# Where the softmax probabilities are divided: VectorE or ScalarE, in a two-layer transformer kernel

## The chip, the cores and the metric

One core of a Trainium2 chip runs the whole kernel. The metric is device time in microseconds (us), the median of a few runs. The core has five engines with a queue each: TensorE (PE; its weight loads are shown as PEld), VectorE (DVE), ScalarE (ACT), GpSimd (POOL) and SyncE (SP, which issues the loads from HBM). An engine runs its queue strictly in the order of the program; engines wait for each other by semaphores.

## The reference, cut to what matters

Two layers, each a feed-forward block, a mixer and a second feed-forward block, over 256 tokens of width 1024 in float32. In the mixer sit three attention branches: eight heads of width 64 (called moba, causal), eight heads of width 64 with a decay added to the scores (fox, causal), and four heads of width 128 over a memory of 256 tokens (mem).

```python
logits = einsum('bhqd,bhkd->bhqk', q, k) * scale (+ decay, + causal mask)
p = softmax(logits, axis=-1)
o = einsum('bhqk,bhkd->bhqd', p, v)
```

The softmax is computed as exp(logit - row maximum), a row sum, and a division of the row by that sum. The change is about the division.

## The kernel before

**Weights.** TensorE multiplies in a rounded float32 format, so each weight is split into a rounded part and a remainder. Weights come in *steps* of 1 MB; a step is two *units* of 128x1024. For each unit ScalarE writes the rounded part (`hi`, L1010), then VectorE writes the remainder (`lo`, L1408), then TensorE runs 8 matmuls on the rounded part (L939) and 4 on the remainder (L944). A ring holds four units: ScalarE may round unit n only when TensorE is done with unit n-4, so both engines work up to two steps ahead of TensorE. In the programs of ScalarE and VectorE the queue of step s therefore holds the two units of step s+2.

**The mixer's order.** The mixer is a list of 50 steps (`MIX`). On each of the three engines a step is: tasks in slot START, first unit of step s+2, tasks MIDDLE, second unit, tasks EARLY, the step's own evacuation of PSUM (`serve`), tasks END. On TensorE, MIDDLE lies between a step's two units and END behind them. A table (`_plan`, L167 to L181) puts the stages of attention into these slots. Attention runs in six *head groups*: 0 and 1 are mem, 2 and 3 moba, 4 and 5 fox; groups 2 to 5 have four heads each, 0 and 1 two. One group goes through:

- `scores`: TensorE's products (L800; L805 for mem), VectorE adds mask or decay and takes the row maximum. The products wait, through `attended`, until VectorE has split the output of the group before (L1698).
- `exps`, ScalarE, START: Exp with the maximum as bias and the row sum in an accumulator, in place in the tile `probs`. For groups 2 to 5 these are eight ACTIVATEs (four of 128x128, four of 128x256; L1176), for groups 0 and 1 four of 128x256 (L1183). Each is followed by a read of the accumulator.
- `share`, VectorE, START of the same step: a reciprocal of the row sums (L1685) and the multiplication in place (L1689 in two instructions, 128x512 and 128x1024; L1692 in one of 128x1024 for mem). The last one increments `probs_ready`.
- groups 2 to 5: `probsT`, 12 transposes by TensorE into PSUM (L816), copied out by ScalarE (L1190) and VectorE (L1680). Groups 0 and 1: GpSimd separates the halves of the words (L1347), SyncE issues a transposing DMA, GpSimd merges (L1351). The first thing either path waits for is `probs_ready`.
- `values`: TensorE's products with the values (L835, L838; L844 for mem), split by ScalarE (L1197) and VectorE (L1698).

Where `exps` and `share` of each group stand, and the transposes: group 2 in the second half of block gate (3,0), with the transposes at the end of the next step y (3,0); group 3 in the first half of gate (3,1), transposes at the end of its second half; group 4 in the second half of gate (0,0), transposes at the end of y (0,0); group 5 in y (0,1), transposes between the two units of the next step. Groups 0 and 1 stand in the first half of qa and in y (1,1).

A block's results lie in one of two pairs of PSUM banks. TensorE begins a block only when the block two before has been taken out of its banks (L867 and below). For a gate block that is the Tanh on ScalarE in `serve` (L1227); the block that follows gate (3,0) by two is kc.

Of the kernel before, what the change touches and what calls it, by code (L numbers as in the profile page):

```python
# [30 lines left out]
ACT = mybir.ActivationFunctionType  # L31
ALU = mybir.AluOpType
AX = mybir.AxisListType

P = 128
DEPTH, SEQ, DM, DFF = 2, 256, 1024, 2816
NT = SEQ // P
# [97 lines left out]
START, MIDDLE, EARLY, END = range(4)  # L135
# [3 lines left out]
def _plan(stage, arg, step, pe=END, act=END, dve=END):  # L139
    for engine, slot in (("PE", pe), ("ACT", act), ("DVE", dve)):  # L140
        TASKS.setdefault((engine, step, slot), []).append((stage, arg))
# [24 lines left out]
for g, scores, exps, turned, summed in [  # L166
    (0, _step_of("y", (1, 0)), _step_of("qa"), None, _step_of("gate", (1, 1), 1)),  # L167
    (1, _step_of("gate", (1, 1), 1), _step_of("y", (1, 1)), None, _step_of("qc")),
    (2, _step_of("gate", (3, 0)), _step_of("gate", (3, 0), 1), _step_of("y", (3, 0)), _step_of("kc")),
    (3, _step_of("kc", None, 1), _step_of("gate", (3, 1)), _step_of("gate", (3, 1), 1), _step_of("y", (3, 1))),  # L170
    (4, _step_of("gate", (0, 0)), _step_of("gate", (0, 0), 1), _step_of("y", (0, 0)), _step_of("gate", (0, 1))),
    (5, _step_of("gate", (0, 1), 1), _step_of("y", (0, 1)), _step_of("gate", (2, 0)), _step_of("gate", (2, 0), 1)),
]:
    _plan("scores", g, scores, pe=END if g == 1 else MIDDLE, dve=END if g == 1 else START)
    _plan("exps", g, exps, act=START)
    _plan("share", g, exps, dve=START)
    if g not in BY_DMA:
        _plan("probsT", g, turned, pe=MIDDLE if g == 5 else END, act=START if g == 5 else EARLY, dve=START if g == 5 else EARLY)
    _plan("values", g, summed, pe=MIDDLE if g == 5 else END, act=START if g == 5 else EARLY,
          dve=START if g in (1, 5) else EARLY)  # L180
# [7 lines left out]
MEM, MOBA, FOX = range(3)  # L188
# [13 lines left out]
def build(nc, x_d, mem_d, w1i_d, w1o_d, win_d, wkv_d, pmix_d, wbr_d, wout_d, w2i_d, w2o_d,  # L202
          gains_d, pos_d, const_d, freq_d, out_d):
    ctx = ExitStack()
    with ctx:
# [32 lines left out]
        den = sb("den", [P, 2, 8])  # L238
        rden = sb("rden", [P, 8])
# [16 lines left out]
        probs = sb("probs", [P, 1536])  # L256
# [30 lines left out]
        def tally(name, per_layer, credit=0):  # L287
            return Tally(ctx.enter_context(nc.semaphore(name)), per_layer, credit)
# [58 lines left out]
        rows_merged = tally("rows_merged", 4)  # L347
        scores_ready = tally("scores_ready", 6)
        max_ready = tally("max_ready", 6)
        probs_ready = tally("probs_ready", 6)  # L350
        planes_ready = tally("planes_ready", len(BY_DMA))
        planes_turned = tally("planes_turned", 16 * len(BY_DMA))
# [643 lines left out]
        def _(act):  # L996
# [151 lines left out]
            def task(L, stage, arg):  # L1148
                if stage == "norm":
                    norm_hi(L, 4)  # L1150
                elif stage == "mk":

                    act.wait_ge(taken_act.sem, taken_act.at(L, release("mk")))
                    for t in range(NT):
                        act.activation(mk_squares[:, t, :], kmem[:, t, :], ACT.Square).then_inc(squares.sem, 1)
                elif stage == "qkT":
                    if arg == MEM:
                        act.wait_ge(qkT_ps.sem, qkT_ps.at(L, 1))
                        for b in range(2):
                            last = act.activation(qkT_buf[:, MEM % 2, 0, 2 * b:2 * b + 2, :],  # L1160
                                                  bank[4 + b][:, :].rearrange("p (c t) -> p c t", c=2), ACT.Copy,
                                                  scale=gain(L, HEAD_AT + 2))
                    else:
                        act.wait_ge(rows_merged.sem, rows_merged.at(L, QC_ROWS + 1))
                        columns = qkT_buf[:, FOX % 2, 0]
                        last = act.activation(columns, columns, ACT.Copy, scale=gain(L, HEAD_AT))
                    last.then_inc(qT_ready[arg].sem, 1)
                elif stage == "exps":

                    act.wait_ge(max_ready.sem, max_ready.at(L, arg + 1))  # L1170
                    if arg // 2 != MEM:
                        for i in range(4):
                            for t in range(NT):
                                at = 768 * (i // 2) + (i % 2) * P if t == 0 else 768 * (i // 2) + SEQ + (i % 2) * SEQ
                                p = probs[:, at:at + (t + 1) * P]
                                last = act.activation(p, p, ACT.Exp, bias=nmx[:, 4 * t + i:4 * t + i + 1], scale=HD ** -0.5,  # L1176
                                                      accum_out=den[:, arg % 2, 4 * t + i:4 * t + i + 1])
                    else:
                        if arg:
                            act.wait_ge(planes_ready.sem, planes_ready.at(L, arg))  # L1180
                        for i in range(2):
                            for t in range(NT):
                                last = act.activation(probs[:, t * 512 + i * SEQ:t * 512 + (i + 1) * SEQ],  # L1183
                                                      bank[4 + t][:, i * SEQ:(i + 1) * SEQ], ACT.Exp,
                                                      bias=nmx[:, 2 * t + i:2 * t + i + 1], scale=MHD ** -0.5,
                                                      accum_out=den[:, arg % 2, 2 * t + i:2 * t + i + 1])
                    last.then_inc(exp_done.sem, 1)
                elif stage == "probsT":
                    act.wait_ge(pT_ps.sem, pT_ps.at(L, BY_PE.index(arg) + 1))
                    act.activation(pT[:, 0, :], bank[4][:, :], ACT.Copy).then_inc(pT_act.sem, 1)  # L1190
                elif stage == "pooled":
                    for i in range(2):
                        act.wait_ge(pooled_ready.sem, pooled_ready.at(L, i + 1))
                        act.activation(brT[1][0][:, i::2, :], sums_of[i][:, i::2, :], ACT.Copy).then_inc(split_hi.sem, 1)
                elif stage == "values":
                    act.wait_ge(pv_ready.sem, pv_ready.at(L, arg + 1))
                    act.activation(attended_parts(arg)[0], bank[7][:, :].rearrange("p (c t) -> p c t", c=2), ACT.Copy)\  # L1197
                        .then_inc(split_hi.sem, 1)
                elif stage == "forget":

                    act.wait_ge(fna_ready.sem, fna_ready.at(L, 1))
                    act.activation(fe, fna, ACT.Exp).then_inc(fe_done.sem, 1)
                    act.wait_ge(fe_done.sem, fe_done.at(L, 1))
                    act.activation(fl, fe, ACT.Ln, bias=1.0).then_inc(fl_done.sem, 1)
                elif stage == "zT":
                    split(L, f"z{arg}")
# [188 lines left out]
        def _(dve):  # L1395
            links = [0]

            def link(ins):

                links[0] += 1  # L1400
                ins.then_inc(vlink, 1)
                dve.wait_ge(vlink, links[0])
# [207 lines left out]
            def scored(t):  # L1610

                at = SEQ * t
                return probs[:, :].rearrange("p (odd n) -> p odd n", odd=2)[:, :, at:at + SEQ * (t + 1)].rearrange("p odd (j k) -> p odd j k", j=2)

            def task(L, stage, arg):
                if stage == "norm":
                    norm_lo(L, 4)
                elif stage == "mk":
                    dve.wait_ge(squares.sem, squares.at(L, 2))
                    head_factors(L, mk_squares, MH)  # L1620
                    for t in range(NT):
                        rows = kmem[:, t, :].rearrange("p (h d) -> p h d", h=MH)
                        last = dve.tensor_tensor(rows, rows, rs[:, t * MH:(t + 1) * MH, None].to_broadcast([P, MH, MHD]), ALU.mult)
                    last.then_inc(norm_mk.sem, 1)
                elif stage == "qkT":
# [5 lines left out]
                    else:  # L1631
                        job, at = (KMEM_ROWS, 3) if arg == MEM else (KC_ROWS, 1)
# [49 lines left out]
                elif stage == "share":  # L1682
                    dve.wait_ge(exp_done.sem, exp_done.at(L, arg + 1))
                    n = 4 if arg // 2 == MEM else 8
                    link(dve.reciprocal(rden[:, 0:n], den[:, arg % 2, 0:n]))  # L1685
                    if arg // 2 != MEM:
                        for t in range(NT):
                            shares = rden[:, 4 * t:4 * t + 4].rearrange("p (odd j) -> p odd j", odd=2)[:, :, :, None].to_broadcast([P, 2, 2, (t + 1) * P])
                            last = dve.tensor_tensor(scored(t), scored(t), shares, ALU.mult)  # L1689
                    else:  # L1690
                        rows_of = probs[:, 0:1024].rearrange("p (h k) -> p h k", h=4)
                        last = dve.tensor_tensor(rows_of, rows_of, rden[:, 0:4, None].to_broadcast([P, 4, SEQ]), ALU.mult)  # L1692
                    last.then_inc(probs_ready.sem, 1)
                elif stage == "values":
                    at = 2 * SPLITS.index(f"o{arg // 2}") + arg % 2
                    dve.wait_ge(split_hi.sem, split_hi.at(L, at + 1))
# [234 lines left out]
```

## Time and profile before

| what | us |
|---|---|
| median of 3 runs | 1334.81 (1334.45 to 1334.81) |
| the profiled execution's own time | 1334.76 |
| its span, first to last instruction | 1332.8 |
| TensorE busy | 1323.6 |
| VectorE busy | 931.3 |
| ScalarE busy | 681.2 |

Matmuls are pipelined and overlap, so a busy time of a single matmul is longer than the distance to the next; what counts is when a group of matmuls starts and whether the engine waited ahead of it. The granted clock of TensorE was 1.00 over the span. A row of a timeline gives the start, the duration, the engine, the line, the operation, output and input, how many instructions are merged in it, and in brackets how long the engine was idle ahead of it and what ended that.

### The profile page before, as it was taken

To read this page: it belongs to the slowest core of one execution; us is meant where nothing else is said; L and a number is where in the kernel's file an instruction comes from. 1 tells how busy PE (TensorE), PEld (TensorE's weight loads), DVE (VectorE), ACT (ScalarE), POOL (GpSimd) and SP (SyncE) were. 2 spreads that over 40 slices of the span, in tenths; PEclk is the share of its full clock that TensorE was granted. 3 is DMA by queue.
4 is the path that set the end of the run, shared out by engine and by line. 5 is a ranking of instruction groups with operands and counts; after the bars stand their busy time and mean duration, and the time that the engine had idled before them with its cause. 6 is when DMAs were issued, how large, how long until landed. Compare 5 with 4: busy or idle time off the path is not lost.

```text
span 1332.8 us, 15823 instructions
## 1 busy us (share of the span) xinstructions
PE 1323.6 (99%) x6140; PEld 1093.0 (82%) x6140; DVE 931.3 (70%) x1182; ACT 681.2 (51%) x952; POOL 259.2 (19%) x256
## 2 busy tenths in 40 slices
PE   9999999999999999999999999999999999999999
PEld 7888888888878888888888888888887888888887
DVE  6666678789887675665475664887999876665653
ACT  5444455554655455444455444556545545545442
POOL 0324402043110002323003240020521000023220
PEclk9999999999999999999999999999999999999999
DMA  9877665567554547767557775645665645477671
GB/s 317 253 218 222 184 232 183 190 196 247 174 176 156 189 140 253 212 216 213 189 192 219 217 228 196 200 154 186 195 221 173 205 158 190 156 227 224 214 213 63
DMA packets 192810, 266.34 MB, mean 200 GB/s; under 512 B 81616, under 2 KB 91360, under 8 KB 192736
## 3 DMA queue, kind: packets, MB, share of 16 engines
q1 hardware_dynamic: 191552, 262.10, 62.8%
q0 software_dynamic: 896, 3.16, 0.7%
q8 instruction: 49, 0.80, 0.3%
q14 instruction: 25, 0.20, 0.0%
q10 hardware_dynamic: 288, 0.07, 0.0%
HBM read 245.37 MB, written 1.06 MB: 185 GB/s over the span
## 4 chain that ended last, share of the span: by engine, by line
PE 93%; DVE 5%; ACT 1%; issue 0%; DMA 0%; SPq 0%; ACTq 0%; DVEq 0%
PE psum L679 24%; PE psum L706 21%; PE psum L939 20%; PE psum L687 12%; PE psum L944 10%; DVE ring_lo L1408 1%; PE psum L897 1%; PE psum L816 1%; PE psum L800 1%; DVE probs L1689 1%; PE psum L835 1%; PE psum L901 1%; DVE qk L1788 1%; PE psum L805 1%; DVE hss L1735 1%
## 5 line engine op out<-in xcount | busy, mean ns | idle before, releaser
L1408 DVE TENSOR_TENSOR ring_lo<-raw,ring_hi 128x1024 fp32r<-128x1024 f32 x459 | 592.3, 1305 | 320.3 <-ACT ring_hi L1010 318.6
L1010 ACT ACTIVATE ring_hi<-raw 128x1024 fp32r<-128x1024 f32 x463 | 481.3, 1048 | 569.0 <-PE psum L687 235.3
L679 PE MATMUL psum<-ring_hi,hT 128*128 128x512 f32 x1408 | 348.0, 389 | 1.4 <-DVE ring_hi L1848 1.4
L679 PEld LDWEIGHTS psum<-ring_hi,hT 128*128 128x128 f32 x1408 | 264.1, 188 | 56.4 <-DVE ring_hi L1848 1.6
L939 PE MATMUL psum<-ring_hi,hT 128*128 128x512 f32 x960 | 240.6, 393 | 0.0
L939 PEld LDWEIGHTS psum<-ring_hi,hT 128*128 128x128 f32 x960 | 178.1, 188 | 38.3 <-ACT ring_hi L1010 0.7
L687 PE MATMUL psum<-ring_lo,hT 128*128 128x512 f32 x704 | 188.4, 389 | 0.0
L1310 POOL COPY planes<-gate 128x1024 uint16<-128x1024 uint16 (+1 forms) x48 | 67.9, 1444 | 532.4 <-DVE gate L1482 532.4
L687 PEld LDWEIGHTS psum<-ring_lo,hT 128*128 128x128 f32 x704 | 131.9, 188 | 27.2
L944 PE MATMUL psum<-ring_lo,hT 128*128 128x512 f32 x480 | 128.6, 390 | 0.5 <-DVE ring_lo L1408 0.5
L706 PE MATMUL psum<-ring_hi,act_hi 128*128 128x512 f32 x352 | 110.4, 389 | 0.0
L706 PE MATMUL psum<-ring_hi,act_lo 128*128 128x512 f32 x352 | 110.3, 389 | 0.0
L1320 POOL COPY prodT<-planes_T 128x512 uint16<-128x512 uint16 (+1 forms) x96 | 88.1, 984 | 106.3 <-DMA planes_T<-planes 106.3
L944 PEld LDWEIGHTS psum<-ring_lo,hT 128*128 128x128 f32 x480 | 89.9, 188 | 20.0 <-DVE ring_lo L1408 1.3
L706 PE MATMUL psum<-ring_lo,act_hi 128*128 128x512 f32 x352 | 98.6, 389 | 0.0
L706 PEld LDWEIGHTS psum<-ring_lo,act_hi 128*128 128x128 f32 x352 | 66.1, 188 | 13.7
L706 PEld LDWEIGHTS psum<-ring_hi,act_hi 128*128 128x128 f32 x352 | 66.1, 188 | 13.7
L706 PEld LDWEIGHTS psum<-ring_hi,act_lo 128*128 128x128 f32 x352 | 66.1, 188 | 13.7
L939 PE MATMUL psum<-ring_hi,brT_hi 128*128 128x512 f32 x128 | 50.8, 397 | 0.0
L939 PE MATMUL psum<-ring_hi,brT_lo 128*128 128x512 f32 x128 | 49.9, 390 | 0.0
L1365 POOL COPY qkT<-prodT 128x512 uint16<-128x512 uint16 x32 | 34.1, 1130 | 66.0 <-DMA prodT<-pool_in 57.2
L944 PE MATMUL psum<-ring_lo,brT_hi 128*128 128x512 f32 x128 | 34.2, 389 | 0.0
(193 smaller groups left out, 1150.5 us busy)
## 6 DMA issues: line engine op xcount, KB each, us to landing
raw<-in_w_ffn_in SPq DMA_DIRECT2D x78, 1024.0 KB, 5.3
raw<-in_w_in SPq DMA_DIRECT2D x64, 1024.0 KB, 5.3
raw<-in_w_ffn_out SPq DMA_DIRECT2D x44, 1024.0 KB, 5.0
raw<-in_w_branch SPq DMA_DIRECT2D x16, 1024.0 KB, 5.2
raw<-in_w_ffn_in SPq DMA_DIRECT2D x19, 512.0 KB, 4.9
raw<-in_w_mem_kv SPq DMA_DIRECT2D x8, 1024.0 KB, 5.1
raw<-in_w_out SPq DMA_DIRECT2D x8, 1024.0 KB, 5.0
forget<-negc_rows POOLq DMA_DIRECT2D x2, 1024.0 KB, 7.3
```

The costliest lines, as they stand in the source:

```text
L679: pe.matmul(outs[t][:, :], hT[part][:, kc, t * P:(t + 1) * P], w[0][:, kc - first, :], start=kc == 0 and part == 0, stop=False)
L687: mm = pe.matmul(outs[t][:, :], hT[0][:, kc, t * P:(t + 1) * P], w[1][:, kc - first, :], start=False, stop=kc == KC - 1)
L706: mm = pe.matmul(bank[4 + 2 * t + half][:, :], a[ap], w[wp][:, half * 512:(half + 1) * 512], start=first and u == 0 and (ap, wp) == (0, 0) ...
L800: mm = pe.matmul(out, buf[rows_of, 0, c0 + j, t * P:(t + 1) * P], buf[rows_of, 1, c0 + j, 0:(t + 1) * P], start=True, stop=True)
L805: mm = pe.matmul(bank[4 + t][:, j * SEQ:(j + 1) * SEQ], buf[:, 0, c0 + j, t * P:(t + 1) * P], buf[:, 1, c0 + j, :], start=True, stop=True)
L939: pe.matmul(outs[t], acts[part][:, kc, t * P:(t + 1) * P], w[0][:, kc - first, :], start=kc == 0 and part == 0, stop=False)
L944: mm = pe.matmul(outs[t], acts[0][:, kc, t * P:(t + 1) * P], w[1][:, kc - first, :], start=False, stop=kc == nk - 1)
L1010: act.activation(unit_out(0, step, k), view, ACT.Copy).then_inc(hi_done.sem, 1)
L1310: last = pool.tensor_copy(planes[:, h * NT * n:(h + 1) * NT * n].rearrange("p (t c) -> p t c", t=NT), halves_of(prod[:, :, 0:n])[:, h])
L1320: last = pool.tensor_copy(words[:, h, t], part)
L1365: last = pool.tensor_copy(words[:, h, t], parts[:, h, t])
L1408: dve.tensor_tensor(unit_out(1, step, k), view, unit_out(0, step, k).bitcast(F32), ALU.subtract)\
```

## The change

ScalarE now divides. VectorE makes the reciprocals alone and signals them with a new semaphore `rden_ready`; ScalarE waits for it and multiplies by them with Copy and a per-row scale, one ACTIVATE for each piece that has a row sum of its own: eight in groups 2 to 5 (four of 128x128, four of 128x256), four of 128x256 in groups 0 and 1, in place in `probs`. `probs_ready` moves to the last of them. In ScalarE's queue the stage stands in slot MIDDLE of the step of `exps`, which is behind the rounding of the first unit and ahead of the rounding of the second.

```diff
-    _plan("share", g, exps, dve=START)
+    _plan("share", g, exps, act=MIDDLE, dve=START)
...
+        rden_ready = tally("rden_ready", 6)
...  ScalarE, task()
+                elif stage == "share":
+                    act.wait_ge(rden_ready.sem, rden_ready.at(L, arg + 1))
+                    if arg // 2 != MEM:
+                        for i in range(4):
+                            for t in range(NT):
+                                at = 768 * (i // 2) + (i % 2) * P if t == 0 else 768 * (i // 2) + SEQ + (i % 2) * SEQ
+                                p = probs[:, at:at + (t + 1) * P]
+                                last = act.activation(p, p, ACT.Copy, scale=rden[:, 4 * t + i:4 * t + i + 1])
+                    else:
+                        for i in range(4):
+                            p = probs[:, i * SEQ:(i + 1) * SEQ]
+                            last = act.activation(p, p, ACT.Copy, scale=rden[:, i:i + 1])
+                    last.then_inc(probs_ready.sem, 1)
...  VectorE, task()
                 elif stage == "share":
                     dve.wait_ge(exp_done.sem, exp_done.at(L, arg + 1))
                     n = 4 if arg // 2 == MEM else 8
-                    link(dve.reciprocal(rden[:, 0:n], den[:, arg % 2, 0:n]))
-                    if arg // 2 != MEM:
-                        for t in range(NT):
-                            shares = rden[:, 4 * t:4 * t + 4].rearrange("p (odd j) -> p odd j", odd=2)[:, :, :, None].to_broadcast([P, 2, 2, (t + 1) * P])
-                            last = dve.tensor_tensor(scored(t), scored(t), shares, ALU.mult)
-                    else:
-                        rows_of = probs[:, 0:1024].rearrange("p (h k) -> p h k", h=4)
-                        last = dve.tensor_tensor(rows_of, rows_of, rden[:, 0:4, None].to_broadcast([P, 4, SEQ]), ALU.mult)
-                    last.then_inc(probs_ready.sem, 1)
+                    dve.reciprocal(rden[:, 0:n], den[:, arg % 2, 0:n]).then_inc(rden_ready.sem, 1)
```

## Rows read from the trace of the kernel before

**Rows 1.** The page's first part: busy us, share of the span, instructions.
```profile
PE 1323.6 (99%) x6140; PEld 1093.0 (82%) x6140; DVE 931.3 (70%) x1182; ACT 681.2 (51%) x952; POOL 259.2 (19%) x256
```

**Rows 2.** Waits over the span: who waited for whom, us in total, times, longest.
```profile
PE psum L816 <- DVE probs L1689: 1.8, 3, 0.8
...
PE psum L800 <- issue: 1.0, 1, 1.0
...
PEld psum L844 <- POOL pT L1351: 0.3, 1, 0.3
```

**Rows 3.** Groups by line and shape, span: busy us, mean ns, idle before.
```profile
L1176 ACT ACTIVATE probs<-probs,nmx 128x256 f32<-128x256 f32 x32 | 15.9, 498 | 0.0
L1176 ACT ACTIVATE probs<-probs,nmx 128x128 f32<-128x128 f32 x32 | 12.5, 392 | 5.4 <-DVE nmx L1658 5.4
...
L1689 DVE TENSOR_TENSOR probs<-probs,rden 128x1024 f32<-128x1024 f32 x8 | 11.4, 1427 | 0.0
L1692 DVE TENSOR_TENSOR probs<-probs,rden 128x1024 f32<-128x1024 f32 x4 | 5.3, 1314 | 0.1
```

**Rows 4.** ScalarE's timeline, first feed-forward block: eight Copies with a per-row scale.
```profile
169.89 3.31 ACT L1047 ACTIVATE memhT_hi<-memN,gains 128x256 fp32r<-128x256 f32 x8 [1.84 <-POOL memN L1335]
```

**Rows 5.** Timeline of four engines, layer 0, head group 2, exps to next scores.
```profile
338.65 1.99 ACT L1010 ACTIVATE ring_hi<-raw 128x1024 fp32r<-128x1024 f32 x2
340.55 1.06 ACT L1227 ACTIVATE gate<-psum 128x512 f32<-128x512 f32 x2
...
339.01 1.83 DVE L1689 TENSOR_TENSOR probs<-probs,rden 128x512 f32<-128x512 f32 x2
340.76 4.63 DVE L1408 TENSOR_TENSOR ring_lo<-raw,ring_hi 128x1024 fp32r<-128x1024 f32 x4
351.35 0.68 DVE L1698 TENSOR_TENSOR brT_lo<-psum,brT_hi 128x512 fp32r<-128x512 f32 x1
...
340.90 1.53 PE L816 MATMUL psum<-const,probs 128*128 128x128 f32 x12
342.18 2.09 PE L939 MATMUL psum<-ring_hi,hT 128*128 128x512 f32 x8
352.24 1.58 PE L800 MATMUL psum<-qkT 64*128 64x128 f32 x16
...
344.98 3.08 POOL L1365 COPY qkT<-prodT 128x512 uint16<-128x512 uint16 x4 [11.59 <-DMA prodT<-pool_in]
```

**Rows 6.** Busy time by stretch: its length, then each engine's, clock, DMA.
```profile
340.80:352.00 11.20, 11.20 (x66) 8.86 (x64) 11.16 (x14) 5.90 (x8) 3.08 (x4) 1.00 0.92 276
```

**Rows 7.** The same place in layer 1, timeline of TensorE, GpSimd and VectorE.
```profile
1001.87 1.53 PE L816 MATMUL psum<-const,probs 128*128 128x128 f32 x12 [0.24 <-DVE probs L1689]
1014.21 1.58 PE L800 MATMUL psum<-qkT 64*128 64x128 f32 x16 [0.95 <-issue]
...
1007.40 3.23 POOL L1365 COPY qkT<-prodT 128x512 uint16<-128x512 uint16 x4 [13.04 <-DMA prodT<-pool_in]
...
1008.78 2.34 DVE L1779 TENSOR_TENSOR z<-z,gate 128x512 f32<-128x512 f32 x2
```

**Rows 8.** Layer 0, head group 3: roundings behind exps, VectorE's division, TensorE's transposes.
```profile
362.29 2.00 ACT L1010 ACTIVATE ring_hi<-raw 128x1024 fp32r<-128x1024 f32 x2
...
364.92 3.48 DVE L1689 TENSOR_TENSOR probs<-probs,rden 128x512 f32<-128x512 f32 x2
...
368.45 1.53 PE L816 MATMUL psum<-const,probs 128*128 128x128 f32 x12 [0.81 <-DVE probs L1689]
```

**Rows 9.** Layer 0, head groups 4 and 5: roundings behind exps, and transposes.
```profile
399.75 2.03 ACT L1010 ACTIVATE ring_hi<-raw 128x1024 fp32r<-128x1024 f32 x2
427.21 2.00 ACT L1010 ACTIVATE ring_hi<-raw 128x1024 fp32r<-128x1024 f32 x2
...
405.90 1.47 PE L816 MATMUL psum<-const,probs 128*128 128x128 f32 x12
429.69 1.47 PE L816 MATMUL psum<-const,probs 128*128 128x128 f32 x12
```

## The prediction

> **What bounds the kernel now.** I read the page first: TensorE is busy 1323.6 of 1332.8 us, VectorE 931.3, ScalarE 681.2 [rows 1]. The reader should see that a microsecond of VectorE is worth nothing by itself; time can only be won where TensorE stands still, and only lost by making it stand still. So the list of waits came second. In the whole span TensorE waits for VectorE's division (L1689) three times, 1.8 us together, and once 1.0 us ahead of the scores' products L800 [rows 2]. That L800 wait is behind `attended`, so behind VectorE's L1698. Third came the timelines around each head group's division, in both layers, since the queues there say who is late and by how much. The same places of the two layers are alike, and I show layer 0 except where they differ.
>
> In head group 2 exps end when the next rounding starts, 338.65. VectorE divides from 339.01 to 340.84; TensorE starts the transposes at 340.90, straight behind its matmuls, and kc's products at 342.18 [rows 5]. So the division ends just in time. In layer 1 it is 0.24 us late [rows 7]. In head group 3 VectorE comes late to the division and takes 3.48 us, and TensorE waits 0.81 [rows 8]; layer 1 has the same picture and a like wait. In group 4 exps end at 399.75 and the transposes start at 405.90, over 6 us later. In group 5 exps end at 427.21 and the transposes start at 429.69, with 2.48 us between [rows 9]; layer 1 repeats both within 0.1 us.
>
> **What is removed.** VectorE loses the multiplications: 1.83 us in a group of four heads where nothing disturbs it [rows 5], 3.48 in group 3 [rows 8], 1.31 in a mem group [rows 3]. Its reciprocal stays.
>
> **What is added.** ScalarE gets eight Copies with a per-row scale. The trace has this operation at 128x256 from SBUF to SBUF: eight in 3.31 us [rows 4]. One alone lasts 0.50, which is also the length of an Exp of that shape, 0.498 [rows 3]; so the next starts (3.31 - 0.50) / 7 = 0.40 after it. A 128x128 piece is shorter by 0.498 - 0.392 = 0.106 [rows 3], so 0.295. From the first start to the last end: 4 x 0.295 + 3 x 0.40 + 0.50 = 2.88 us, and the engine is free for the next after 2.78. Bound from above: the spacing of exps themselves, whose accumulator reads add 0.10 each, gives 3.5. Bound from below: 2.4 if a short piece cost only half of a long one. I take 2.88, since L1047 is the same operation and three quarters of the price rest on it. A mem group has four long pieces: 3 x 0.40 + 0.50 = 1.70. The new waits between ScalarE and VectorE cost about 0.05 each way, as TensorE starts 0.06 behind VectorE's end in [rows 5].
>
> The Trainium skill, "ScalarE: Activation LUTs", Rules for kernel authors, says that multiplications belong on VectorE rather than ScalarE. The rows of this case agree, 2.88 against 1.83. The same skill's "SBUF — State Buffer", Who interferes with whom, says that a VectorE operation with two SBUF inputs contends with GpSimd's reads while ScalarE never waits for anyone. The 3.48 of group 3 against 1.83 fits that; by it the division on ScalarE keeps its 2.88 there too, and if it did not, group 3 would give no gain and the sum would be 1.2 us higher.
>
> **What it is queued behind.** ScalarE must first round a unit: 1.99 us for two, 0.93 until the next can start [rows 5]. So `probs_ready` comes 0.93 + 2.88 = 3.81 after the end of exps instead of 2.19 (338.65 to 340.84).
>
> *Head group 2.* The division runs from 339.58 to 342.46, the transposes start at 342.5 instead of 340.90: 1.6 us later in both layers (1003.5 instead of 1001.87). Then something else is late: behind the division ScalarE still rounds the second unit and only then makes the Tanh that empties gate (3,0)'s banks, which kc needs. Before, the Tanh ran 340.55 to 341.61, ahead of kc's 342.18. Now the rounding takes 342.36 to 343.4 and the Tanh 343.3 to 344.35; kc starts at 344.4, not at 342.5 + 1.28. That is +2.2 us on TensorE.
>
> VectorE is late next. It works without a gap from 340.80 to 352.00 [rows 6] until its L1698 ends at 352.03, and TensorE's L800 starts 0.2 later [rows 5]. Its relief does not carry through: its second remainder waits for the rounding that ends at 343.4, where it began at 340.76 + 1.15 = 341.9 before (+1.5). Its third waits for a rounding that stands behind the Tanh and ends at 344.25 + 1.05 = 345.3, 0.7 after the second is done at 344.6. From there its order is the old one, 2.3 us later, so that L1698 ends at 354.3, about when TensorE reaches L800 with its own +2.2. GpSimd's copies at 344.98 to 348.06 now meet two remainders. What such a meeting costs shows in layer 1: L1779 takes 2.34 us beside GpSimd's copies from 1007.40 [rows 7], 1.0 more than its two instructions would alone (2 x 0.68, taking L1698's length for them). Bounds 0 and 1.0; I take 0.7, as the overlap is most of GpSimd's 3.08. So layer 0 loses 3.0 (2.3 to 3.3). In layer 1 TensorE already waited 0.95 ahead of L800 [rows 7]; VectorE comes 2.3 later, L1779 no longer meets GpSimd (-1.0), a remainder does (+0.4): +1.7 (1.3 to 2.2).
>
> *Head group 5.* From 427.21: rounding, division 428.14 to 431.02, transposes 431.08 instead of 429.69: +1.4 in each layer. y (0,1) has no Tanh behind it. The copies of the transposes, next in both queues, move by about as much as TensorE; if they added to it, it would show as a wait ahead of L835, and I see none coming.
>
> *Head group 3.* VectorE delivers the reciprocal at 364.92; ScalarE has ended exps and a rounding by 363.3 [rows 8], waits for it, and divides from 364.93 to 367.81. Transposes at 367.87 instead of 368.45: -0.6 in each layer.
>
> *Head group 4.* Division ends at 399.75 + 3.81 = 403.6, before 405.90. Nothing; the later Tanh ends at 405.5, still ahead of the block that follows the transposes. If 1.6 us of that cover were missing it would cost like group 2.
>
> *Head groups 0 and 1.* Before, the division ended 0.36 (exps' end to division's start, 338.65 to 339.01 in [rows 5]) + 1.31 after exps; now 0.93 + 1.70 after, so 1.0 us later where VectorE was prompt. GpSimd's chain and the transposing DMA take it up; the products behind it waited 0.3 us once in the run [rows 2]. SyncE's queue waits with the transpose, with weight loads behind it; no wait of ScalarE for a load stands anywhere near these steps, so the loads run ahead by more than 1.0. I price all this at 0, covered by that lead and by GpSimd's; without the cover at most 1.0 in one group of each layer.
>
> The sum: 3.0 + 1.7 + 2 x 1.4 - 2 x 0.6 = +6.3 us. On the profiled execution's 1334.76 (span 1332.8 and 1.96 around it; the median is 1334.81) that is 1341.1.
>
> **The rivals.** *Not slower: VectorE's relief reaches TensorE.* [Rows 6] speak for it: VectorE has no gap there, and both its waits in [rows 2] would go. Price: -1.8 - 1.0, so 1332.0. It decides on one point: the eight Copies of group 2 would have to end by 340.84, within 1.26 us of 339.58, 0.16 each. [Rows 4] speak against it, with 0.40 for a long piece. The Trainium skill's "Perfetto Trace Analysis", Optimizing Scalar/DVE Operations, allows this move when VectorE is saturated; here VectorE is 70% busy and no run yet shows which side wins.
>
> *Only the direct delays, and old waits repaid.* Groups 2 and 5 lose 1.6 and 1.4 twice, the wait at L800 and group 3's waits of about 0.9 go in full: 6.0 - 1.0 - 1.8 = +3.2, 1338.0, or a little less with the lower bound of a Copy (-0.5 at four places: 1336.0). For it: TensorE's delay gives VectorE time. Against: group 3's wait is counted from the scores, which move along with TensorE.
>
> *The DMA-turned groups lose too.* 1.0 in group 0 or 1 of each layer: 1341.1 + 2.0 = 1343.1. For it: the one wait in [rows 2]; against: there GpSimd itself was the late one.
>
> *The change doesn't do what it says:* a table load between Exp and Copy, ahead of each division. Against: the rounding, a Copy too, starts straight behind exps [rows 5]. I give it no price beyond the upper bound of a Copy, 3.5 instead of 2.88: +0.6 in groups 2, 3 and 5 of both layers, 1344.7.
>
> **How the numbers follow.** Forecast 0.67; direct delays only 0.14, two thirds of it inside 0.2%; DMA-turned groups 0.11; dearer Copies 0.03; VectorE's relief 0.05. 0.2% is 2.7 us, about what a measurement of this kernel can tell from no change: 1332.1 to 1337.5. So faster 0.05, same 0.09, slower 0.86. The range leaves out a tenth on each side: from 1337.6, below the direct delays alone, to 1344.4, above the DMA rival and near the dear Copies.
>
> **What would show each step.** ScalarE's division of a group of four heads lasts 2.9 us; TensorE waits some 1.6 us for ScalarE ahead of group 2's transposes and 1.4 ahead of group 5's; 0.6 for the Tanh ahead of kc; less than now in group 3; group 4 none. The forecast is wrong if a Copy is far from 0.3 to 0.4, or if VectorE's queue behind group 2 closes up by more than 1 us before L1698.

## The result, and the profile after

The changed kernel takes 1341.27 us (median of 5 runs, 1340.71 to 1341.54) against 1334.81 (5 runs): a ratio of 1.0047, 95% interval 1.0036 to 1.0058, or +6.5 us. The span of its profiled execution is 1339.7 us.

The page's first part, of the kernel after:

```profile
PE 1325.5 (99%) x6140; PEld 1094.5 (82%) x6140; DVE 905.8 (68%) x1162; ACT 708.4 (53%) x1032; POOL 263.0 (20%) x256
```

Against [rows 1] VectorE has lost 25.5 us of work and ScalarE has gained 27.2, and the kernel is slower: neither number says anything until it meets a wait of TensorE. The list of waits does, of the kernel after:

```profile
PE psum L817 <- ACT probs L1196: 6.2, 6, 1.9
...
PE psum L801 <- issue: 1.5, 2, 0.8
...
PE psum L940 <- ACT gate L1241: 0.8, 2, 0.4
```

Where TensorE waited three times and 1.8 us for VectorE's division [rows 2], it now waits six times and 6.2 us for ScalarE's. The wait for the Tanh ahead of kc is new, and the one ahead of the scores (L801, L800 before) stands in both layers instead of one.

The timeline of ScalarE, VectorE, GpSimd and TensorE in layer 0, head group 2, which answers to [rows 5]; everything here lies 0.36 us later than before for a reason outside the change (the first feed-forward block, at 128 us, is already 0.3 later):

```profile
339.01 1.05 ACT L1011 ACTIVATE ring_hi<-raw 128x1024 fp32r<-128x1024 f32 x1
339.96 2.87 ACT L1196 ACTIVATE probs<-probs,rden 128x128 f32<-128x128 f32 x8
342.72 1.05 ACT L1011 ACTIVATE ring_hi<-raw 128x1024 fp32r<-128x1024 f32 x1
343.67 1.06 ACT L1241 ACTIVATE gate<-psum 128x512 f32<-128x512 f32 x2
...
343.81 1.23 DVE L1422 TENSOR_TENSOR ring_lo<-raw,ring_hi 128x1024 fp32r<-128x1024 f32 x1 [2.49 <-ACT ring_hi L1011]
345.71 3.18 DVE L1422 TENSOR_TENSOR ring_lo<-raw,ring_hi 128x1024 fp32r<-128x1024 f32 x2 [0.68 <-ACT ring_hi L1011]
354.80 0.68 DVE L1704 TENSOR_TENSOR brT_lo<-psum,brT_hi 128x512 fp32r<-128x512 f32 x1
...
345.45 4.75 POOL L1379 COPY qkT<-prodT 128x512 uint16<-128x512 uint16 x4 [11.69 <-DMA prodT<-pool_in]
...
342.88 1.53 PE L817 MATMUL psum<-const,probs 128*128 128x128 f32 x12 [1.47 <-ACT probs L1196]
344.79 2.11 PE L940 MATMUL psum<-ring_hi,hT 128*128 128x512 f32 x8 [0.38 <-ACT gate L1241]
355.69 1.58 PE L801 MATMUL psum<-qkT 64*128 64x128 f32 x16 [0.76 <-issue]
```

Read it as a chain of three waits. The transposes wait 1.47 us for the division. kc waits 0.38 more for the Tanh, which stands behind the second rounding; from the start of the transposes to kc it is 1.91 us, where [rows 5] had 1.28. VectorE, idle for 2.49 and 0.68 us because its roundings come late, meets GpSimd's copies with two remainders (3.18 us, against 2.35 for two undisturbed; [rows 5] has four in 4.63) and is late for the scores, 0.76. From the end of exps to the scores' products it is 16.68 us, where [rows 5] had 13.59.

The same place in layer 1, TensorE, to [rows 7]:

```profile
1007.57 1.53 PE L817 MATMUL psum<-const,probs 128*128 128x128 f32 x12 [1.85 <-ACT probs L1196]
1009.47 2.11 PE L940 MATMUL psum<-ring_hi,hT 128*128 128x512 f32 x8 [0.38 <-ACT gate L1241]
...
1020.29 1.58 PE L801 MATMUL psum<-qkT 64*128 64x128 f32 x16 [0.69 <-issue]
```

Layer 0, head group 3, to [rows 8], and group 5, to [rows 9]; ScalarE's division and TensorE's transposes:

```profile
368.35 2.88 ACT L1196 ACTIVATE probs<-probs,rden 128x128 f32<-128x128 f32 x8 [1.55 <-DVE rden L1699]
371.28 1.53 PE L817 MATMUL psum<-const,probs 128*128 128x128 f32 x12 [0.18 <-ACT probs L1196]
...
430.99 2.86 ACT L1196 ACTIVATE probs<-probs,rden 128x128 f32<-128x128 f32 x8
433.90 1.53 PE L817 MATMUL psum<-const,probs 128*128 128x128 f32 x12 [1.24 <-ACT probs L1196]
```

In group 3 ScalarE itself waits 1.55 us for the reciprocal, and TensorE's wait still falls from 0.81 to 0.18.

### The profile page after: what moved, and what is told of

It is laid out like the page before. It is cut to its first block, busy times and chain, and to the rows that moved or that the text cites. A ratio compares the mean times of both kernels' runs of the same rounds, so it can differ in the third digit from the quotient of the medians.

```text
span 1339.7 us, 15883 instructions
## 1 busy us (share of the span) xinstructions
PE 1325.5 (99%) x6140; PEld 1094.5 (82%) x6140; DVE 905.8 (68%) x1162; ACT 708.4 (53%) x1032; POOL 263.0 (20%) x256
## 4 chain that ended last, share of the span: by engine, by line
PE 90%; DVE 5%; ACT 3%; issue 1%; DMA 0%; SPq 0%; ACTq 0%; DVEq 0%
PE psum L680 24%; PE psum L707 21%; PE psum L940 18%; PE psum L688 12%; PE psum L945 9%; DVE ring_lo L1422 1%; ACT probs L1196 1%; PE psum L898 1%; ACT probs L1177 1%; PE psum L801 1%; PE psum L817 1%; PE psum L836 1%; DVE hss L1741 1%; DVE qk L1794 1%; PE psum L902 1%
## 5 line engine op out<-in xcount | busy, mean ns | idle before, releaser
L688 PEld LDWEIGHTS psum<-ring_lo,hT 128*128 128x128 f32 x704 | 132.0, 188 | 27.2
L1379 POOL COPY qkT<-prodT 128x512 uint16<-128x512 uint16 x32 | 37.1, 1226 | 62.6 <-DMA prodT<-pool_in 53.7
```

The costliest lines, as they stand in the source:

```text
L688: mm = pe.matmul(outs[t][:, :], hT[0][:, kc, t * P:(t + 1) * P], w[1][:, kc - first, :], start=False, stop=kc == KC - 1)
L1379: last = pool.tensor_copy(words[:, h, t], parts[:, h, t])
```

## The experiments

Theory A, that of the prediction: the cost sits where the division delays TensorE, place by place. Theory B: ScalarE's added work slows the rounding of weights in proportion, wherever it stands. Each timed run is compared with runs of the kernel before on the same chip. Where a delay at one place is given, it is read from two profiles: by how much the distance between the starts of the same matmul grows across that place.

**One group at a time.** The edit lets ScalarE divide in the listed groups and keeps VectorE's code for the rest:

```diff
+BY_ACT_SHARE = (2,)        # (5,), (3,), (0, 1, 4)
...
-                elif stage == "share":
+                elif stage == "share" and arg in BY_ACT_SHARE:
...
+                    if arg in BY_ACT_SHARE:
+                        dve.reciprocal(rden[:, 0:n], den[:, arg % 2, 0:n]).then_inc(rden_ready.sem, 1)
+                        return
+                    link(dve.reciprocal(rden[:, 0:n], den[:, arg % 2, 0:n]))
...
```

Group 2 alone: 

> ScalarE divides in head group 2 alone, the other five groups stay with VectorE. Theory A (the cost sits where the division delays TensorE, group by group): +5.0 us against before, 3.1 in layer 0 and 2.0 in layer 1, so about 1339.8; TensorE waits 1.5 to 1.9 us for ScalarE ahead of the transposes, 0.4 for the Tanh ahead of kc, 0.7 ahead of the next scores. Theory B (ScalarE's added work slows the rounding of weights in proportion, 2.8 us of some 14 in a layer): +1.3 us, 1336.1.

Measured: 1339.72 us, before 1334.95, ratio 1.0038 (1.0025 to 1.0050): +4.8. The waits of TensorE in that run:

```profile
PE psum L818 <- ACT probs L1197: 3.5, 2, 1.9
PE psum L818 <- DVE probs L1707: 1.5, 2, 0.8
...
PE psum L941 <- ACT gate L1242: 0.8, 2, 0.4
```

Two waits for ScalarE's division, two for the Tanh, and the two for VectorE's division that group 3 had before. Those are 1.5 us together, where they were 1.6 before (0.81 and 0.78), so TensorE's delay in group 2 has given VectorE next to no lead in group 3.

Group 5 alone: 

> ScalarE divides in head group 5 alone. Theory A: +2.8 us, 1.4 in each layer, as a wait of 1.2 ahead of the transposes and nothing behind, so 1337.6. Theory B: +1.3 us, 1336.1, the same as for any group of four heads.

Measured: 1337.78, ratio 1.0023 (1.0014 to 1.0032): +2.8. TensorE waits twice for ScalarE, 2.5 us together, and nothing else is new.

Group 3 alone: 

> ScalarE divides in head group 3 alone. Theory A: -1.2 us, 0.6 in each layer, 1333.6: VectorE hands over the reciprocal late and ScalarE's 2.9 us end before VectorE's 3.5 would. Theory B: +1.3 us, 1336.1.

Measured: 1333.69, ratio 0.9991 (0.9982 to 1.0000): -1.3. The interval touches 1, but B's +1.3 lies far outside it, and in the profile TensorE gains 0.65 and 0.66 us at group 3's transposes, and nothing above 0.15 elsewhere.

Groups 0, 1 and 4: 

> ScalarE divides in head groups 0, 1 and 4 alone. Theory A: no change, 1334.8 within 0.4, since the transposes of group 4 and GpSimd's chain of groups 0 and 1 have cover. Theory B: +2.7 us, 1337.5 (2 x 1.6 + 2.8 us of added work in a layer).

Measured: 1334.76, ratio 0.9998 (0.9989 to 1.0007): no change that can be told. 4.8 + 2.8 - 1.3 - 0.2 = +6.1, against +6.5 for all six at once. The same eight Copies in each of two layers (four in a mem group) cost 4.8, 2.8, nothing or less than nothing, by their place; theory B falls in all four runs.

**The place in ScalarE's queue.** All six groups divided by ScalarE, ahead of both roundings:

```diff
-    _plan("share", g, exps, act=MIDDLE, dve=START)
+    _plan("share", g, exps, act=START, dve=START)
```

> As the change, but the division stands ahead of both roundings in ScalarE's queue. It can start when the reciprocal is there, 0.36 us after exps instead of 0.93, so the transposes of groups 2 and 5 come 0.57 us earlier; but ScalarE idles for those 0.36 and the Tanh behind everything comes 0.36 later. Theory A (in group 2 the Tanh and VectorE's queue bind, in group 5 the transposes): group 2 +0.4 in each layer, group 5 -0.6, group 3 unchanged: -0.4 us against the change, 1340.9. Rival (the wait ahead of the transposes is the loss in both groups): -2.3 us, 1339.0.

Measured: 1342.78, ratio 1.0059 (1.0047 to 1.0072): 1.5 us above the change, where I expected 0.4 below it (the kernel before took 1334.83 here and 1334.81 beside the change). The rival of 1339.0 is further off still. The profiles of the two differ by 1.05 us. Group 2 has +0.6 and +0.2 of it (0.4 expected in each layer): its wait ahead of the transposes falls to 1.25 and that for the Tanh grows to 1.33 (0.38 in the change). Group 5 has -0.4 in each layer (-0.6 expected): its transposes come 0.55 earlier, and 0.18 comes back ahead of the products with the values. The rest, +0.25 in layer 0 and +0.9 in layer 1, is at the mem groups, which I took as covered. SyncE's queue in layer 0, of the change and then of this run:

```profile
275.58 0.38 SPq L479 DMA_DIRECT2D raw<-in_w_in  x1
276.48 4.53 SPq L580 DMA_TRANSPOSE prodT<-pT  x1
```
```profile
276.84 0.38 SPq L479 DMA_DIRECT2D raw<-in_w_in  x1
277.27 5.06 SPq L580 DMA_TRANSPOSE prodT<-pT  x1
```

Here the probabilities are ready earlier (GpSimd's first copy starts at 272.69, 273.40 in the change), yet the transposing DMA is issued 0.8 later: ahead of it stands a weight load, and the load waits for a remainder whose rounding now comes behind the division. GpSimd's merge ends 1.3 later. In layer 1 group 1 loses most, and there the last of three loads is issued at 970.40 instead of 967.84 and the transpose 2.1 later, with TensorE only 0.6 later so far, again the change and then this run:

```profile
959.92 8.29 SPq L479 DMA_DIRECT2D raw<-in_w_in  x3
968.74 4.56 SPq L580 DMA_TRANSPOSE prodT<-pT  x1
```
```profile
961.26 9.50 SPq L479 DMA_DIRECT2D raw<-in_w_in  x3
970.81 5.00 SPq L580 DMA_TRANSPOSE prodT<-pT  x1
```

The remainders that the last loads wait for end at 967.81 in the change and at 970.38 here. The products with the values wait for GpSimd's merge in this run, and did not in the change:

```profile
PE psum L845 <- POOL pT L1365: 0.4, 1, 0.4
...
PEld psum L845 <- POOL pT L1365: 1.6, 3, 0.8
```

Between the profiles the miss is 1.45 us, from 0.4 below to 1.05 above: 1.2 at the mem groups, 0.4 at group 5, less the 0.15 by which this profile is ahead from its start. So the cover of the mem groups that the prediction counted on is real for the change and gone when the division moves ahead of the first rounding.

Behind both roundings instead (the same line with `act=EARLY`):

> As the change, but the division stands behind both roundings. Transposes of groups 2 and 5 come 0.93 us later. Theory A: group 5 loses 0.93 in each layer; in group 2 the Tanh ends when it did, and kc starts 0.3 later, but TensorE's next wait ahead of the scores takes that up, as VectorE's queue is no later; group 3 still waits for the reciprocal: +1.9 us against the change, 1343.2. Rival (order in ScalarE's queue does not matter, only the sum of its work): 1341.3. Rival (the transposes alone bind): +3.7, 1345.0.

Measured: 1345.98, ratio 1.0084 (1.0071 to 1.0098), runs from 1344.5 to 1347.5: 2.8 above what A expected, and above both rivals. The places show why. In layer 1 group 2 takes as long from exps to scores as in the change, 16.5 us, as A says: kc comes 0.35 later after exps and the wait ahead of the scores falls from 0.69 to 0.30. The rival by which the transposes alone bind had 0.93 more there, and the rival by which the order does not matter had no change in group 5, which is 0.95 later in layer 1. In layer 0 the same matmuls are slower. TensorE in layer 0 and layer 1, group 2:

```profile
344.12 2.35 PE L817 MATMUL psum<-const,probs 128*128 128x128 f32 x12 [2.78 <-ACT probs L1196]
346.13 2.99 PE L940 MATMUL psum<-ring_hi,hT 128*128 128x512 f32 x8
...
1012.08 1.53 PE L817 MATMUL psum<-const,probs 128*128 128x128 f32 x12 [2.44 <-ACT probs L1196]
1013.37 2.09 PE L940 MATMUL psum<-ring_hi,hT 128*128 128x512 f32 x8
```

And the busy times by stretch there (length, each engine's, then the granted clock, the DMA share and GB/s):

```profile
341.00:344.00 3.00, 0.34 (x2) 0.00 (x0) 1.75 (x2) 3.00 (x10) 0.00 (x0) 1.00 1.11 304
344.00:346.00 2.00, 1.88 (x11) 1.88 (x12) 0.00 (x0) 2.00 (x5) 0.45 (x1) 0.66 1.07 201
346.00:348.00 2.00, 2.00 (x8) 1.61 (x7) 1.99 (x2) 1.40 (x2) 2.00 (x3) 0.50 1.01 381
348.00:350.00 2.00, 2.00 (x10) 1.67 (x9) 2.00 (x3) 0.00 (x0) 2.00 (x2) 0.98 0.15 58
```

Behind the wait the granted clock was 0.50, the lower of TensorE's two levels (1.2 of 2.4 GHz), and back at 0.98 in the stretch from 348.00. Group 5 of layer 0 shows the same behind 2.18 us. Two runs ask about that.

Group 5 alone behind both roundings (the two edits above, with `(5,)` and `act=EARLY`): 

> ScalarE divides in head group 5 alone, behind both roundings: the wait ahead of group 5's transposes is 2.2 us in each layer, 1.0 longer than in the run with group 5 alone in the change's place. By the queue alone: 2 x (1.4 + 0.93) = +4.7 us against before, 1339.5. If such a wait also lowers the granted clock behind it, as in layer 0 of the run with all groups behind both roundings, the matmuls behind it run at 0.50 for a few us and each time costs up to 1.6 more: 1339.5 to 1342.7, with the granted clock of the stretch showing which.

Measured: 1342.28, ratio 1.0054 (1.0040 to 1.0068). In its profile the wait is 2.18 us in both layers, followed by a clock of 1.00 in layer 0 and of 0.61 and 0.53 over the next 4 us of its stretches in layer 1.

All groups behind both roundings, executed once more: 

> The kernel with all groups behind both roundings once more, one look. Its four long waits (groups 2 and 5, two layers) were followed by a granted clock of 0.50 in layer 0 and of 1.00 in layer 1. If the place in the program decides, the same two places show it again and the time is 1346; if not, other places or another number of them do, and the time moves by about 1 to 1.6 us for each, from 1343.2 with none.

Measured: 1348.36. All four places show the lower clock this time, those of layer 1 too:

```profile
1104.00:1106.00 2.00, 2.00 (x14) 1.90 (x12) 1.23 (x3) 0.40 (x1) 0.00 (x0) 0.68 0.93 351
1106.00:1108.00 2.00, 2.00 (x6) 1.52 (x6) 1.71 (x3) 1.15 (x2) 0.00 (x0) 0.50 0.43 167
```

What a fall of the clock costs shows where the same place had one in this execution and none in the first. Group 5 of layer 1, the transposes and the second row of eight matmuls behind them, in the first execution and then in this one:

```profile
1102.94 1.53 PE L817 MATMUL psum<-const,probs 128*128 128x128 f32 x12 [2.18 <-ACT probs L1196]
...
1107.07 1.98 PE L940 MATMUL psum<-ring_hi,hT 128*128 128x512 f32 x8
```
```profile
1103.68 1.89 PE L817 MATMUL psum<-const,probs 128*128 128x128 f32 x12 [2.18 <-ACT probs L1196]
...
1109.41 1.99 PE L940 MATMUL psum<-ring_hi,hT 128*128 128x512 f32 x8
```

The wait is 2.18 us in both; from the transposes to the second row it is 4.13 us without the fall and 5.73 with it, 1.6 more. In group 2 of layer 1 it is 11.70 and 12.91 us from the transposes to the scores, 1.2 more: there the wait of 0.30 ahead of the scores goes. With these as an estimate of every fall, two falls, of 1.6 and 1.2, taken from 1345.98 leave 1343.2, which A expected for the queues alone; one of 1.6 taken from the profiled execution of group 5 alone (1341.21) leaves 1339.6, where 1339.5 was expected. The other executions fit: by their mean granted clock the five of all groups are 1344.47 (0.999), 1345.87 and 1345.98 (0.997), 1347.35 and 1347.45 (0.996), and this one is 1348.36 (0.995); those of group 5 alone are 1341.16 and 1341.21 (0.999) and 1342.28 to 1342.70 (0.997). The place does not decide: the same wait at the same place was followed by either level. What does is open.

**The Tanh.** As the change, with the Tanh of gate (3,0) ahead of the second rounding:

```diff
                     tasks(L, i, MIDDLE)
+                    if (kind, arg, half) == ("gate", (3, 0), 1):
+                        serve(L, MIX0 + i, kind, arg, half)
+                        ahead(L, MIX0 + i, 1)
+                        continue
                     ahead(L, MIX0 + i, 1)
```

> As the change, but in the step of group 2 the Tanh of gate (3,0) stands ahead of the rounding of the second unit. The 0.4 us wait of TensorE for the Tanh ahead of kc goes. Theory A (VectorE's queue binds at the next scores, and its second remainder now starts 0.95 later, its third 0.3 later): no gain, the wait ahead of the scores grows instead, 1341.3 to 1341.8. Rival (the Tanh is a loss by itself): -1.1 us, 1340.2.

Measured: 1342.15, ratio to before 1.0052 (1.0040 to 1.0065): no gain on the change's 1341.27, and 0.4 above the upper end of what I expected. The timeline of VectorE, then that of TensorE, in layer 0, group 2:

```profile
344.54 4.54 DVE L1426 TENSOR_TENSOR ring_lo<-raw,ring_hi 128x1024 fp32r<-128x1024 f32 x3 [3.45 <-ACT ring_hi L1011]
```
```profile
343.94 2.09 PE L940 MATMUL psum<-ring_hi,hT 128*128 128x512 f32 x8
...
350.38 0.65 PE L836 MATMUL psum<-pT,vals 128*64 128x256 f32 x4 [0.72 <-issue]
...
355.88 1.58 PE L801 MATMUL psum<-qkT 64*128 64x128 f32 x16 [1.03 <-issue]
```

kc no longer waits, but VectorE's remainders begin later, and the time comes back as 0.72 ahead of the values' products and 1.03 ahead of the scores: 17.09 us from exps to scores, 16.68 in the change. The wait ahead of the values' products was not in my estimate. VectorE's queue is what binds there.

**A version that beats both.** As before, except in group 3, where VectorE divides the four short pieces while ScalarE divides the four long ones:

```diff
+                        dve.tensor_tensor(scored(0), scored(0), shares, ALU.mult).then_inc(probs_ready.sem, 1)
...
+                            for t in (1,):
+                                last = act.activation(p, p, ACT.Copy, scale=rden[:, 4 * t + i:4 * t + i + 1])
...
+                    last.then_inc(long_ready.sem, 1)
...
                     pe.wait_ge(probs_ready.sem, probs_ready.at(L, arg + 1))
+                    if arg in BY_ACT_SHARE:
+                        pe.wait_ge(long_ready.sem, long_ready.at(L, 1))
```

> As before, except in head group 3: VectorE divides the four short pieces and ScalarE the four long ones, side by side. ScalarE's part is 1.7 us instead of 2.9, VectorE's at most 1.4 instead of 3.5. Theory A: ends at 366.6 on the old timeline, ahead of the 367.5 at which TensorE is done with its matmuls, so the whole wait of 0.9 in each layer goes: -1.9 us against before, 1332.9. Rival (what VectorE loses or gains in this step comes back in the next one): 1334.8.

Measured: 1333.30, ratio 0.9988 (0.9979 to 0.9996): -1.5 against before. In layer 0 both parts start together, end at 366.94 and 367.15, and the transposes start straight behind the matmuls, with no wait. The timelines of VectorE, of ScalarE and of TensorE, in this order:

```profile
365.44 1.50 DVE L1707 TENSOR_TENSOR probs<-probs,rden 128x512 f32<-128x512 f32 x1
```
```profile
365.44 1.71 ACT L1200 ACTIVATE probs<-probs,rden 128x256 f32<-128x256 f32 x4 [1.55 <-DVE rden L1704]
```
```profile
368.03 1.47 PE L821 MATMUL psum<-const,probs 128*128 128x128 f32 x12
```

That TensorE's wait in group 3 goes is shown: in the profiles its transposes come 0.95 us earlier in layer 0 and 1.01 in layer 1, the 1.9 that was expected, though VectorE's part took 1.50 us and not 1.4. Of this the medians show 1.5. By the medians alone this version can't be told from group 3 alone on ScalarE (-1.3); by the places it gains some 0.3 more in each layer.

## Why the prediction was right, step by step

The forecast was 1341.1 and the measurement 1341.27. Its terms, from the two profiles (a group's term is by how much the delay against before grows across its place):

| step | forecast | measured |
|---|---|---|
| division on ScalarE, four heads / mem | 2.88 / 1.70 | 2.86 to 2.88 / 1.70 to 1.71 |
| group 2, layer 0 | +3.0 | +3.1 |
| group 2, layer 1 | +1.7 | +2.0 |
| group 3, each layer | -0.6 | -0.6 |
| group 4, groups 0 and 1 | 0 | 0 (-0.1) |
| group 5, each layer | +1.4 | +1.4 |

The sum of the measured terms, with the 0.3 us of the first block that have nothing to do with the change, is 3.1 + 2.0 - 1.2 + 2.8 + 0.3 - 0.1 = 6.9, as the spans differ. That the forecast meets the median within 0.2 us is in part luck: without the first block the terms add up to 6.6, against 6.3 in the forecast, and the medians are 6.5 apart.

**The price** was right because the trace of before held the same operation in a row of eight. (Its lower bound, with a short piece at half of a long one, adds up to 2.5 and not 2.4: 4 x 0.20 + 3 x 0.40 + 0.50.) **Place by place** is shown by the three runs of single groups and the one of the three groups with cover. The *Tanh* step was right: kc comes 0.62 us later behind the transposes than before in each layer, where 0.6 was forecast; the profile shows 0.38 of it as a wait. The Tanh-first run shows that it is no loss by itself: VectorE behind it is later. **VectorE's relief** did not carry through, as forecast; two remainders beside GpSimd's copies cost 0.8 in layer 0 (0.7 forecast) and 0.7 in layer 1 (0.4 forecast), the one term that was off, by 0.3.

The rival that VectorE's relief would reach TensorE is refuted: VectorE had the time and spent it waiting for ScalarE's roundings. That the old waits are repaid happened only in small part: ahead of the scores the wait grew from 1.0 to 1.5 in all, and fell only in layer 1, from 0.95 to 0.69. Group 3's waits did shrink, but by ScalarE's shorter division: with group 2 alone on ScalarE they were still 1.5 together, of 1.6 before. The DMA-turned groups lost nothing in the change (group 0's products with the values start 0.36 later in layer 0, the offset that was there before), but they did when the division moved ahead of the first rounding. The prediction looked at the loads behind the transpose; the one ahead of it, which that run shows, was not in its reason for the cover. No ACTIVATE of the division had a table load ahead of it: both profiles have nine, at the same places of the program.

The Trainium skill's "ScalarE: Activation LUTs", Rules for kernel authors, puts multiplications on VectorE rather than ScalarE. The runs agree for groups 2 and 5 (+4.8 and +2.8 us on ScalarE); for groups 0, 1 and 4 the engine made no difference, and for group 3 ScalarE was the better by 1.3. The Trainium skill's "SBUF — State Buffer", Who interferes with whom, has a VectorE operation with two SBUF inputs contend with GpSimd's reads, and ScalarE wait for nobody. The traces of group 3 agree: VectorE's division took 3.48 us beside two copies of GpSimd from 364.83 to 367.31 (1.83 in group 2, with none beside it), ScalarE's 2.88 beside the same copies from 368.26 to 371.28, as everywhere.

## What to carry to other kernels

Price a moved operation where it stands: how long is the path from its input to its output now, how long with what it is queued behind on the new engine, and when does the engine that sets the end want the result. The busy share of either engine decides nothing; the same eight instructions in each layer cost 4.8, 2.8, 0 or -1.3 us here. Then follow what is queued behind the moved work, through every queue, since a delayed rounding came back as a late Tanh, a late remainder and, with the division ahead of the first rounding, a late DMA transpose behind a weight load.

## What the runs showed of the hardware

A wait of TensorE can cost more than its length. In the profiles with waits of up to 1.86 us behind the division (the change, the groups in the change's place, the division ahead of the roundings, the Tanh first, group 3 split) the granted clock was 1.00 over the span; of the executions without a profile one of group 2 alone had a mean of 0.999, at 1339.73 us no longer than the others. Behind waits of 2.18 to 2.79 us the clock fell to 0.50 in seven of ten cases, and in the two places compared above a fall added 1.6 us (group 5) and 1.2 (group 2). I had priced a wait at its length; that was right for the change and 2.8 us too little for the division behind both roundings.
